# Start addresses of the matmul operands: every operand at a multiple of 512 bytes

**Trace summary.** The page is one execution under the profiler, slowest core; times in us unless marked ns, Lnnn a source line. Parts: engine busy times, 40 slices in busy tenths (PEclk is TensorE's granted clock), DMA queues, the critical chain, the costliest instruction groups (busy, mean ns, idle before and its releaser), DMA issues. The chain is left out here.

```text
span 2074.6 us, 37951 instructions
## 1 busy us (share of the span) xinstructions
PE 2039.4 (98%) x14911; PEld 1891.6 (91%) x14911; DVE 1695.1 (82%) x2106; ACT 1223.3 (59%) x1535; POOL 481.8 (23%) x254
## 2 busy tenths in 40 slices
PE   9999999999999999999999999999999999999997
PEld 9999999999999999999999999999877777777775
DVE  6787868668677887868667767998799999999998
ACT  5335565654334444565654336444478888888886
POOL 4994000007941992000008920000000000000000
PEclk9999999999999999999999999999999999999999
DMA  9775554257765774544257754445669999999994
GB/s 267 270 253 182 164 162 148 97 170 236 253 225 184 257 258 161 177 151 160 82 173 244 262 173 146 129 142 177 240 262 370 370 375 367 372 367 369 368 373 189
DMA packets 239229, 483.74 MB, mean 233 GB/s; under 512 B 10644, under 2 KB 179008, under 8 KB 222752
## 3 DMA queue, kind: packets, MB, share of 16 engines
q1 hardware_dynamic: 227168, 444.11, 61.1%
q0 software_dynamic: 11360, 37.21, 5.4%
q10 hardware_dynamic: 608, 1.12, 0.2%
HBM read 481.31 MB, written 1.09 MB: 233 GB/s over the span
## 5 line engine op out<-in xcount | busy, mean ns | idle before, releaser
L821 PE MATMUL misc<-xhl,ring_low 128*128 128x256 f32 x1568 | 437.3, 279 | 0.0
L820 PE MATMUL misc<-xhl,high_b 128*128 128x256 f32 x1376 | 384.9, 280 | 0.0
L822 PE MATMUL misc<-xhl,high_b 128*128 128x256 f32 x1376 | 383.7, 279 | 0.0
L821 PEld LDWEIGHTS misc<-xhl,ring_low 128*128 128x128 f32 x1568 | 294.7, 188 | 0.8
L3305 DVE TENSOR_TENSOR ring_low<-ring,high_b 128x2048 fp32r<-128x2048 f32 x128 | 287.0, 2283 | 0.6 <-issue 0.6
L2566 DVE TENSOR_TENSOR ring_low<-ring,high_b 128x2048 fp32r<-128x2048 f32 x92 | 252.2, 2780 | 12.6 <-ACT high_b L1919 12.3
L820 PEld LDWEIGHTS misc<-xhl,high_b 128*128 128x128 f32 x1376 | 259.5, 189 | 0.9
L822 PEld LDWEIGHTS misc<-xhl,high_b 128*128 128x128 f32 x1376 | 260.0, 189 | 0.0
L2279 ACT ACTIVATE high_b<-ring 128x2048 fp32r<-128x2048 f32 x124 | 235.7, 1914 | 34.1 <-DMA ring<-in_w_dram 33.3
L1807 POOL TENSOR_SCALAR arena<-arena,cact 128x1024 f32<-128x1024 f32 x56 | 223.3, 3987 | 5.7 <-DMA arena<-in_w_ada_dram 2.4
L1951 ACT ACTIVATE misc<-arena 128x256 f32<-128x256 f32 x66 | 25.7, 389 | 309.4 <-DVE arena L2618 309.4
(11 more groups left out here) (494 smaller groups left out, 5559.1 us busy)
## 6 DMA issues: line engine op xcount, KB each, us to landing
ring<-in_w_dram SPq DMA_DIRECT2D x128, 1024.0 KB, 7.7
ring<-in_w_in_dram SPq DMA_DIRECT2D x72, 1024.0 KB, 5.4
ring_d<-in_w_dram SPq DMA_DIRECT2D x128, 512.0 KB, 4.9
ring<-in_ffn_w_gate_dram SPq DMA_DIRECT2D x44, 1024.0 KB, 5.4
ring<-in_ffn_w_up_dram SPq DMA_DIRECT2D x44, 1024.0 KB, 9.0
ring_d<-in_ffn_w_down_dram SPq DMA_DIRECT2D x88, 512.0 KB, 7.0
arena<-in_w_ada_dram POOLq DMA_DIRECT2D x48, 512.0 KB, 4.9
ring<-in_w_out_dram SPq DMA_DIRECT2D x20, 1024.0 KB, 4.9
```

The lines of the kernel that those rows point to most:

```text
L820: pe.matmul(dst, wh, ml, start=start, stop=False, **kw)
L821: pe.matmul(dst, wl, mh, start=False, stop=False, **kw)
L822: return pe.matmul(dst, wh, mh, start=False, stop=stop, **kw)
```

**Starting point.**

| what | before |
|---|---|
| median of three runs | 2081.2 us |
| span of the profiled execution | 2074.6 us |
| TensorE products, busy | 2039.4 us (98%), 14911 |
| TensorE weight loads, busy | 1891.6 us (91%), 14911 |
| VectorE busy | 1695.1 us (82%) |
| ScalarE busy | 1223.3 us (59%) |
| GpSimd busy | 481.8 us (23%) |
| mean granted clock of TensorE | 0.996 |

**Task.**

```python
for i in range(DEPTH):                                   # first block, DEPTH = 2
    x = x + 0.5 * swiglu(rms_norm(x, ffn1_norm[i]), w_gate, w_up, w_down)   # 1024 -> 2816 -> 1024
    h = rms_norm(x, mix_norm[i])
    z, xbc, dt_raw, q, k, v = split(h @ w_in[i])
    xbc = silu(causal_depthwise_conv(xbc, conv_w[i], conv_b[i]))
    y_ssd = ssd_mixer(xbc, dt_raw, z, ...)               # gated by silu(z), normed
    y_att = dilated_attention(rms_norm(q), rms_norm(k), v)
    x = x + concatenate([y_ssd, y_att]) @ w_out[i]
    x = x + 0.5 * swiglu(rms_norm(x, ffn2_norm[i]), ...)
# second block: x = x + ga1 * hybrid_mixer(modulate(rmsnorm(x)));
#               x = x + ga2 * hierarchical_moe(modulate(rmsnorm(x))); then a final modulated norm
```

**Change tried.** The raw xbc rows get 80 numbers of padding behind them, so that what follows in the arena (`in_z`, `hidhl`, `xhl` among it) begins at byte 0 of a 512-byte line. The shifts of the rows, of the second block's rows and of the low half of the gated product become 0. Nothing is computed otherwise, and no instruction is added or taken away.

```diff
-SHIFT_X = {0: 0, 1: 32, 2: 0, 3: 0, 4: 32, 5: 0}
+PERIOD = 128
+XRAW = -(-NX * (SEQ + CONV_K - 1) // PERIOD) * PERIOD
+SHIFT_X = {0: 0, 1: 0, 2: 0, 3: 0, 4: 0, 5: 0}
 SHIFT_HID = {0: 0, 1: 0, 2: 0, 3: 0}
-SHIFT_U2 = 48
-Y_LOW = 48
+SHIFT_U2 = 0
+Y_LOW = 0
...
-        A_Z = 2 * 2 * SEQ + NT * D + LINES + NX * (SEQ + CONV_K - 1) + NX * SEQ
+        A_Z = 2 * 2 * SEQ + NT * D + LINES + XRAW + NX * SEQ
...
-        A_HID = A_HIGH + NX * (SEQ + CONV_K - 1) + NX * SEQ + 3 * NT * D
-        A_X = A_HIGH + NX * (SEQ + CONV_K - 1) + NX * SEQ + 4 * NT * D
+        A_HID = A_HIGH + XRAW + NX * SEQ + 3 * NT * D
+        A_X = A_HIGH + XRAW + NX * SEQ + 4 * NT * D
...
-        hidh, hidl = halves_of(hidhl, 0, 2)
+        hidh, hidl = hid_at[0]
         rows_at = {u: halves_of(xhl, SHIFT_X[u], KD) for u in SHIFT_X}
-        xh, xl = halves_of(xhl, 0, KD)
+        xh, xl = rows_at[1]
...
         xraw = part([NX, SEQ + CONV_K - 1])
+        part([XRAW - NX * (SEQ + CONV_K - 1)])
```

**Forecast.** TensorE's product rate was taken to bound the kernel wherever the change acts. A quarter of at most 27 us, 7 us, was expected as gain, giving 2074 us, range 2052 to 2096; the slower side meant about 2095 us.

**Effect.** The edit cost 1.7% of the run time.

The changed kernel takes 2113.2 us (median of four runs, 2108.9 to 2114.2) beside 2080.0 us before: a ratio of 1.0166, with a 95% interval of 1.0143 to 1.019. It is slower by 33 us.

The account below looks back on a forecast made before the run.

Parts of the forecast that it names:

- That TensorE bounds the kernel there, and only its rate can move the end: First feed-forward stage: TensorE busy 149.81 of 150 us at full clock, so only its matrix-product rate can move the end.
- That the place alone does not choose the rate: In one stage with unchanged places, products stood 113 and 118 ns apart; something a short stall can flip chooses.
- That the expert stage, at 227 ns with rows and weights at byte 0, shows line starts to be compatible with the faster rate: Expert stage: 512-column products at byte 0 take 227 ns, twice 113, so line starts were held compatible with the faster rate.
- The gain of 7 us: Before the experts: some 6,000 slower products allow at most 27 us; aligned starts bring about a quarter; faster 0.44.
- The other side that was named: Operands both at byte 0 disturb each other's reads: some 3,000 products, experts' 256-column cases included, lose 13 us; slower 0.27.

**Why the prediction was wrong.**

**The main cause.** Products of 256 columns, with a weight load each, start 120.0 ns apart when the streamed operand and the loaded one begin at the same place in a 256-byte period (distance 0), and 113.3 or 117.8 ns apart at the 192 bytes that most of them had before. The change made the distance 0 everywhere. With the padding kept and only the rows, hidden rows and gated product put back to their old places, the kernel took 2075.0 us instead of 2113.2; with everything moved by 192 bytes together, so that the distances stayed 0, it took 2112.0.

**That TensorE bounds the kernel there, and only its rate can move the end:** right. In the first feed-forward it is busy 150.00 of 150 us after the change, and the loss accrues product by product: 34.3 us up to the 12000th, just ahead of the experts.

**That the place alone does not choose the rate, because one stage showed 113 and 118 ns at unchanged places:** this is true of the 192 bytes, and it was taken for all places. At distance 0 there is one rate: from 50 to 200 us the changed kernel's products stand 120 ns apart without exception. In a kernel whose first feed-forward had its normed rows at distance 0 and its hidden rows at 192, the products went from 120.0 to 113.2 ns and back with each chunk.

**That the expert stage, at 227 ns with rows and weights at byte 0, shows line starts to be compatible with the faster rate:** the step that failed. That stage streams 512 columns for each load, and the inference carried its 227 ns over to 256 columns as twice 113. What the runs showed in its place is 120.0 ns at distance 0 for 256 columns, the slowest rate that any distance gave. For 512 columns 0 is a good place: with the weights moved to byte 192 the experts' products became slower, 233 ns.

**The gain of 7 us, from a rate drawn anew after each stall:** it had the wrong sign. At distance 0 nothing is drawn, and some 10,000 products got slower by 2 to 7 ns each instead of a quarter of 6,000 getting faster by 4.5. (2.2 ns is what each lost in the first feed-forward, where 117.8 became 120.0; 6.7 ns where 113.3 did.)

**The other side that was named, operands at the same byte disturbing each other's reads:** that operands at the same byte make the products slower is what happened; that their reads disturb each other is a reading of it that no run tested. It was given 118 ns and 3,000 products, 13 us. It measured 120 ns, and it took the stretches at 118 ns along with those at 113, hence 33 us. The products of 256 columns that this side gave to the experts don't exist: the trace has none there.

The Trainium skill says on its page "TensorE: Matmul & The Clock Gate", section "Step-by-step: what each phase is for", that loading the next tile's weights doesn't steal SBUF read bandwidth from the running matmul. This case's traces differ at least in the effect: at a granted clock of 1.00 the same products go from 113.3 to 120.0 ns by the distance between the two operands alone, and their loads from 187 or 188 to 192 ns; the measurement decides. That it is read bandwidth which the two share is not shown.

What stays open: what draws 113.3 or 117.8 ns at 192 bytes. The rate changes at stalls (in the kernel before at 515.7 us, where TensorE waited, from 113 to 118), but also at the entry from a chunk at another distance, and no run took this apart. Whether the two reads meet in some part of the memory wasn't tried. And as the high and low weights begin at the same place in a line, the runs don't tell whether the distance to a product's own weights counts or the one to the weights that are loaded meanwhile.

**What to carry to other kernels.**

When TensorE is saturated by products that each load their own weights, the start addresses of the streamed and the loaded operand are a parameter to measure: here they were worth 1.7% of the kernel's time, and up to 6% of a product's (113.3 ns against 120.0). Give them a distance that is not a multiple of 256 bytes (nor of 128, by these runs) for 256 columns, and measure 512 columns apart, as there distance 0 was the best of the three places compared. Judge it by the distance between starts in a timeline: the listed durations (279 to 283 ns) hide it. Round alignment is no virtue by itself, and one shape's evidence does not carry over to another.

**What the runs showed of the hardware that was not expected.**

- At a granted clock of 1.00, the level of 2.4 GHz, 113.3 ns are 272 cycles and 120.0 ns are 288, which is 16 and 32 over the 256 columns. The rates between fall on no such step: 116.8, 117.8 and 118.7 ns are 280, 283 and 285 cycles.
- The weight loads tell distance 0 too: 187 or 188 ns in a stretch at 113 ns, 192 at 120 (1000 of 1000 loads from 60 to 180 us of the changed kernel). At 118 ns they don't agree: one in three took 192 ns in the kernel before (340 of 1018), and none with the weights moved instead of the rows (0 of 1019).
- The period is 256 bytes, not 512: 0 and 256 both gave 120.0 ns, 128 and 384 both gave 118.7.
- The Trainium skill, "TensorE: Matmul & The Clock Gate", section "Back-to-back issue gap", has the spacing set by load and product together, and an isolated gap of N / 2.4 + 2.5 ns. For 256 columns that is an estimate of 109.2 ns; no stretch of nine distances here averaged below 113.2 ns, in any of the seven traces.
